# Moving the bulk loads of a transformer block kernel to other points of its queue

### What is the reference?

```python
u = rms_norm(h, norm_mix[l])
proj = u @ w_in[l]
z_rwkv, c_q, c_kv, k_rope, gate_a, gate_b = _split(proj, IN_SIZES)
...
y_a = rwkv7_branch(...)          # recurrence over 1,024 tokens, then @ w_o_rwkv
y_b = mla_branch(...)            # causal attention, 8 heads, then @ w_o_mla
merged = jax.nn.sigmoid(gate_a) * y_a + jax.nn.sigmoid(gate_b) * y_b
h = h + merged @ w_out[l]
f = rms_norm(h, norm_ffn[l]) @ w_ff_up[l]
h = h + jnp.square(jax.nn.relu(f)) @ w_ff_down[l]
return rms_norm(h, norm_final)
```

### What does the change do?

The computation and the bytes loaded stay the same. `wo_mla` and the two rows `lnw` and `lnb` are issued ahead of the stores of the inverted blocks, once half of the attention scores are made. The first gate block waits for the four G products, the second for the four X21 products. `wout` goes as eight loads of 512 KB, two beside each gate block from the fourth to the seventh. `wo` goes as two loads of 1 MB after the last gate block. The first feed-forward block waits for the first y product, and the third is issued behind the second.

```diff
+                sp.wait_ge(s_sc, NH // 2)
+                sp.dma_start(wo_mla[:], a["w_o_mla"]).then_inc(s_wo, 16)
+                sp.wait_ge(s_ev, EV["qT"] + 1)
+                sp.dma_start(lnw[:], a["ln_w"].partition_broadcast(P)).then_inc(s_ln, 16)
+                sp.dma_start(lnb[:], a["ln_b"].partition_broadcast(P)).then_inc(s_ln, 16)
+
                 sp.wait_ge(s_xd, 1)
                 sp.dma_start(x11_dram[:]...)
...
                 load_blocks(1, s_x22l)
                 sp.wait_ge(s_q1, INVERSE_ZEROED)
                 load_blocks(0, s_x11l)
-                sp.wait_ge(s_sc, NH // 2)
-                sp.dma_start(wo_mla[:], a["w_o_mla"]).then_inc(s_wo, 16)
-                sp.wait_ge(s_ev, EV["qT"] + 1)
-                sp.dma_start(lnw[:], ...); sp.dma_start(lnb[:], ...)
                 sp.wait_ge(s_pv, NH)
...
+                sp.wait_ge(s_gm[0], 4)
                 for n in range(2 * GATES):
-                    if n == GATE_SLOTS - 1:
+                    if n == 1:
                         sp.wait_ge(s_gm[1], 4)
                     if n >= GATE_SLOTS:
                         sp.wait_ge(s_gh, G_PIECES * (n - GATE_SLOTS + 1))
                     sp.dma_start(wgate[n % GATE_SLOTS][:], a["w_gate"][n]).then_inc(s_gw[n % GATE_SLOTS], 16)
-                    if n == 1:
-                        sp.wait_ge(s_wo, 16)
-                        sp.dma_start(wo[:], a["w_o_rwkv"]).then_inc(s_wo, 16)
-                    if n == 6:
-                        sp.wait_ge(s_tk, NT)
-                        sp.wait_ge(s_as, NT // 2)
+
+                    k = n - GATE_SLOTS
+                    if 0 <= k < KD // 2:
+                        sp.wait_ge(s_tk, 2 * (k + 1))
+                        sp.wait_ge(s_as, k + 1)
                         for j in range(2):
-                            sp.dma_start(wout[j][:], a["w_out"][:, j * KD // 2:(j + 1) * KD // 2, :]).then_inc(s_wout, 16)
-                sp.wait_ge(s_gh, G_PIECES * 6)
+                            sp.dma_start(wout[j][:, k, :], a["w_out"][:, j * KD // 2 + k, :]).then_inc(s_wout, 16)
+                for j in range(2):
+                    sp.wait_ge(s_gh, G_PIECES * (2 * GATES - 3 + j))
+                    sp.dma_start(wo[:, j * RC // 2:(j + 1) * RC // 2, :], a["w_o_rwkv"][:, ...]).then_inc(s_wo, 16)
                 sp.dma_start(xown[:], a["x_own"]).then_inc(s_late, 16)
                 sp.dma_start(nfin[:], a["norm_final"].partition_broadcast(P)).then_inc(s_late, 16)
                 sp.wait_ge(s_tk, 2 * NT)
                 sp.wait_ge(s_as, NT)
+                sp.wait_ge(s_ym, 1)
                 load_ff(0)
-                sp.wait_ge(s_xp, NC)
-                load_ff(2)
                 sp.wait_ge(s_gh, 2 * GATES * G_PIECES)
                 load_ff(1)
+                load_ff(2)
                 sp.wait_ge(s_ym, 2)
                 sp.wait_ge(s_bv, 1)
                 load_ff(3)
...
-                pe.wait_ge(s_wo, 32)
+                pe.wait_ge(s_wo, 48)
...
-                pe.wait_ge(s_wout, 32)
+                pe.wait_ge(s_wout, 16 * KD)
```

More of the change, by code:

```diff
@@ L503, in _ @@
                 load_blocks(0, s_x11l)
-                sp.wait_ge(s_sc, NH // 2)
-                sp.dma_start(wo_mla[:], a["w_o_mla"]).then_inc(s_wo, 16)
-                sp.wait_ge(s_ev, EV["qT"] + 1)
-                sp.dma_start(lnw[:], a["ln_w"].partition_broadcast(P)).then_inc(s_ln, 16)
-                sp.dma_start(lnb[:], a["ln_b"].partition_broadcast(P)).then_inc(s_ln, 16)
                 sp.wait_ge(s_pv, NH)
@@ L519, in _ @@
                     sp.dma_start(wgate[n % GATE_SLOTS][:], a["w_gate"][n]).then_inc(s_gw[n % GATE_SLOTS], 16)
-                    if n == 1:
-                        sp.wait_ge(s_wo, 16)
-                        sp.dma_start(wo[:], a["w_o_rwkv"]).then_inc(s_wo, 16)
-                    if n == 6:
-                        sp.wait_ge(s_tk, NT)
-                        sp.wait_ge(s_as, NT // 2)
+                    k = n - GATE_SLOTS
+                    if 0 <= k < KD // 2:
+                        sp.wait_ge(s_tk, 2 * (k + 1))
+                        sp.wait_ge(s_as, k + 1)
                         for j in range(2):
-                            sp.dma_start(wout[j][:], a["w_out"][:, j * KD // 2:(j + 1) * KD // 2, :]).then_inc(s_wout, 16)
-                sp.wait_ge(s_gh, G_PIECES * 6)
+                            sp.dma_start(wout[j][:, k, :], a["w_out"][:, j * KD // 2 + k, :]).then_inc(s_wout, 16)
+                for j in range(2):
+                    sp.wait_ge(s_gh, G_PIECES * (2 * GATES - 3 + j))
+                    sp.dma_start(wo[:, j * RC // 2:(j + 1) * RC // 2, :], a["w_o_rwkv"][:, j * RC // 2:(j + 1) * RC // 2, :]).then_inc(s_wo, 16)
                 sp.dma_start(xown[:], a["x_own"]).then_inc(s_late, 16)
```

### Where does the old version spend its time?

How to read it: one execution, slowest core, us unless ns; L and a number is a source line. 1 busy time by engine, 2 the same in 40 slices (tenths; PEclk the granted TensorE clock), 3 DMA queues, 4 the chain that set the end, 5 groups by cost and what they waited for, 6 DMA issues and landing times.

```text
span 501.6 us, 8994 instructions; the slowest of 8 cores (492.4 to 501.6 us)
## 1 busy us (share of the span) xinstructions
PE 455.3 (91%) x3794; PEld 325.4 (65%) x3794; DVE 316.3 (63%) x492; ACT 277.3 (55%) x376; POOL 73.9 (15%) x60
## 2 busy tenths in 40 slices
PE   0999999999999989899749899989869999999995
PEld 0557777767766845477746677767644577777773
DVE  2997558585647479895312566543855679777742
ACT  4946664775669396544212665544225387666631
POOL 1001112111010000001001355444711000000000
PEclk9999999999999999999957999997988999999998
DMA  8911011131143496006795224394467589999501
GB/s 217 294 44 33 10 44 42 43 73 43 29 84 136 133 299 112 1 0 179 142 284 198 85 86 149 123 302 189 169 209 295 186 263 314 340 346 329 235 1 42
DMA packets 39563, 76.50 MB, mean 153 GB/s; under 512 B 30593, under 2 KB 30593, under 8 KB 35425
## 3 DMA queue, kind: packets, MB, share of 16 engines
q1 hardware_dynamic: 39522, 75.92, 49.4%
HBM read 71.33 MB, written 3.67 MB: 150 GB/s over the span
## 4 chain that ended last, share of the span: by engine, by line
PE 73%; DVE 12%; ACT 5%; issue 5%; DMA 4%; SPq 1%; DVEq 0%; ACTq 0%
PE bank L1359 18%; PE bank L1886 9%; PE bank L1864 6%; PE bank L1739 5%; PE bank L1869 3%; PE bank L1832 3%; PE bank L1693 2%; PE bank L1645 2%; DMA w_raw<-in_w_z 2%; PE bank L1807 2%; PE bank L1706 2%; PE bank L1629 2%; PE bank L1373 2%; DVE xs L432 2%; DVE xprod L430 2%
## 5 line engine op out<-in xcount | busy, mean ns | idle before, releaser
L1359 PE MATMUL bank<-u_hi,w_hi 128*128 128x512 f32 x160 | 68.0, 425 | 11.6 <-DVE u_lo L976 11.6
L1282 DVE TENSOR_TENSOR ff_lo<-ff,ff_hi 128x1024 fp32r<-128x1024 f32 x56 | 64.9, 1220 | 13.5 <-ACT ff_hi L902 13.5
L902 ACT ACTIVATE ff_hi<-ff 128x1024 fp32r<-128x1024 f32 x56 | 54.7, 1048 | 22.1 <-PE bank L1886 16.2
L1359 PE MATMUL bank<-u_lo,w_hi 128*128 128x512 f32 x160 | 64.2, 401 | 0.0
L1359 PE MATMUL bank<-u_hi,w_lo 128*128 128x512 f32 x160 | 64.1, 400 | 0.0
L1359 PEld LDWEIGHTS bank<-u_hi,w_hi 128*128 128x128 f32 x160 | 30.8, 192 | 25.4 <-issue 18.9
L601 POOL TENSOR_TENSOR wgate_lo<-wgate,wgate_hi 128x512 fp32r<-128x512 f32 x24 | 31.7, 1333 | 33.0 <-ACT wgate_hi L845 33.0
L571 POOL TENSOR_TENSOR w_lo<-w_raw,w_hi 128x1024 fp32r<-128x1024 f32 x8 | 19.6, 2448 | 114.3 <-ACT w_hi L634 114.3
L1359 PEld LDWEIGHTS bank<-u_hi,w_lo 128*128 128x128 f32 x160 | 30.9, 193 | 7.9 <-issue 1.4
L1359 PEld LDWEIGHTS bank<-u_lo,w_hi 128*128 128x128 f32 x160 | 30.7, 192 | 7.3
L1864 PE MATMUL bank<-ff_hi,hT_hi 128*128 128x512 f32 x64 | 25.9, 405 | 0.5 <-ACT hT_hi L928 0.5
(11 more groups left out here) (301 smaller groups left out, 994.5 us busy)
## 6 DMA issues: line engine op xcount, KB each, us to landing
ff<-in_w_ff_up SPq DMA_DIRECT2D x8, 2048.0 KB, 12.9
ff<-in_w_ff_down SPq DMA_DIRECT2D x8, 2048.0 KB, 13.1
wgate<-in_w_gate SPq DMA_DIRECT2D x8, 1024.0 KB, 6.5
w_raw<-in_w_z SPq DMA_DIRECT2D x10, 512.0 KB, 4.5
xT<-in_xT SPq DMA_DIRECT2D x8, 512.0 KB, 10.7
wout<-in_w_out SPq DMA_DIRECT2D x2, 2048.0 KB, 17.0
own_slot<-in_w_own SPq DMA_DIRECT2D x3, 1024.0 KB, 6.6
wo_mla<-in_w_o_mla SPq DMA_DIRECT2D x1, 2048.0 KB, 13.4
```

The source lines that it names most:

```text
L902: nc.scalar.activation(ff_hi[n % FF_HIS][:, piece], ff[n % FF_SLOTS][:, piece], ACT.Copy).then_inc(s_wh, 1)
L1282: nc.vector.tensor_tensor(ff_lo[n % FF_SLOTS][:, piece], ff[n % FF_SLOTS][:, piece], ff_hi[n % FF_HIS][:, piece].bitcast(F32), ALU.subtrac ...
L1359: ins = mm(ps[2 * b + g], st[b][:, k, :], mv[:, k, t], start=(k == 0 and m == 0), stop=(k == KD - 1 and m == 2))
```

### What were the times without the change?

| what | value |
|---|---|
| time of three runs | 504.1, 514.0 and 555.69 us, median 514.0 |
| profiled execution, its own time | 503.41 us |
| its span, slowest core (core 6) | 501.6 us |
| spans of the eight cores | 492.4 to 501.6 us |
| mean granted TensorE clock of the cores | 0.962 to 0.975 |
| TensorE busy (core 6) | 455.3 us, 91% |
| VectorE, ScalarE busy | 316.3 us (63%), 277.3 us (55%) |
| mean DMA rate | 153 GB/s, 76.50 MB |

### Did it help?

The kernel now needs 1.7% less time.

| | before | changed |
|---|---|---|
| median of the runs | 509.05 us (504.04 to 555.69, 4 runs) | 495.57 us (494.28 to 495.73, 4 runs) |
| ratio to before | 1 | 0.9833, 95% interval 0.9802 to 0.9864 |
| span of the slowest core in the profile | 501.6 us | 493.7 us |
| spans of the eight cores | 492.4 to 501.6 us | 485.6 to 493.7 us |

The change saves 1.7%, some 8.5 us of 504.

The account below looks back on a forecast made before the run. The prediction took TensorE (91% busy) to bound the kernel. Savings of 12.5 us, 2.3 plus 3.0 us and some 1 us, summed as 17 to 19, less 3 us charged, left 16: from 504.1 to 488 us, range 481 to 500.

Parts of the forecast that it names:

- The step that failed: Block products: without the loads, 256 G products need 4.5 us, freeing 11.0; `wo_mla` products return 1.9; 12.5 us kept.
- The second term: Recurrence: with `wout` in 512 KB slices, the stop ending its burst and the low clock vanish, 2.3 plus 3.0 us.
- The third term: End of the recurrence: the first feed-forward load no longer meets it, saving some 1 us.
- The charge of 3 us: After y: feed-forward blocks queue up together and ScalarE splits the first before evacuating `merged`, costing 3 us.

### Why was the prediction wrong?

The forecast was 488 us, range 481 to 500: 16 us less than 504.1. The direction was right, and 495.57 us lies in the range. The size was too large by almost half: a ratio of 0.9833 is 8.5 us.

**Main cause of the outcome.** The change takes the bulk loads from under the block products of the inverse (32x32 matrix products, the first 256 records of which are called the G products here; each product leaves two records). TensorE's stops there, in which it waits for nothing that the profile names, shrink from 7.8 to 2.7 us in the mean of the eight cores, and the stretch from the first of these products to the last `wo_mla` product shrinks from 30.3 to 24.3 us. That is 6.0 of the 6.3 us that the mean core gains. With this part of the change alone the kernel took 0.9888 of the time before. With 2 MB of loads put back under the products, all else as changed, the stops grew again from 2.7 to 4.6 us. What the loads delay is the next packet of instructions: it started 5.4 us after the end of the first stop before the change, 1.5 us after it in the changed kernel, 3.9 us with the 2 MB put back (means of the cores). Its transfer did not grow: 0.9 to 1.3 us before, 0.9 to 2.2 in the changed kernel.

**The step that failed: without the loads, the G products run on at the rate of the first 104 records, at the full clock (12.5 us gained with the `wo_mla` products behind them).** The step took both stops and the low clock for consequences of a full DMA. Measured were 6.0 us (7.6 us on core 6, from which the 12.5 were read, 31.4 to 23.8). In the changed kernel TensorE still stops for 1.65 and 1.20 us with the DMA share at 0.00 (core 3), and the clock still falls to 0.50 on all eight cores. The bulk loads only made longer what is there without them. The instruction queue of the page shows 30 packets in 0.49 MB, 16 KB each; most stops stand 128 matrix records and their 128 weight loads apart, and these records take 17 ns each at the full clock, 2.2 us in all. All 81 stops counted in six kernels end 1.1 to 1.9 us after such a packet has landed. When four larger products were spread between them, every stop went and the clock stayed at 1.00 on all cores: the stretch took 21.1 us in place of 24.3, with 3.6 us more work. With the same four products ahead of the run it took 24.5 us, and the stop that was left stood at the same place in the instruction stream. So the changed kernel's 24.3 us are 17 of work, 2.7 of stops and 4.6 of low clock, and the last two are what the forecast had counted as saved. The forecast read the rate of the first 104 records as one that can be kept; it is the rate of work whose instructions are already there. No row names the supply of instructions as what TensorE waits for; the spacing, the packets and the spread products together show it. (Two other kernels with the same loads here as the changed one took 22.3 and 23.5 us, so the 24.3 and its parts hold to about 1 us.)

The Trainium skill, "Runtime: NRT & Kernel Launch", section "Instruction fetch mechanics", says that engines fetch instructions in blocks of 16 KiB, 256 of them, ahead of use, and that crossing a block is mostly hidden. The spacing of the stops agrees with the block; that it is hidden does not hold in this run of small products, where it shows as 0.6 to 2.1 us in the changed kernel, mostly with the DMA idle, and as up to 5.3 us behind bulk loads.

**The clock was put down to the stops alone.** With three waits of 0.89 us forced among the spread products the clock never left 1.00; in an unbroken run of the small ones it fell to 0.50 behind a stop of only 0.38 us. Longer stops do go with a fall outside such a run: before the change two cores lost the clock at stops of 2.0 and 2.6 us behind six larger records and 87 small ones. The Trainium skill, "TensorE: Matmul & The Clock Gate", section "HAM oscillation — how this bites in real kernels", describes the fall as what waits for data do to short bursts of work, in an example with waits of 3 to 5 us. Waits of 0.89 us, three of them, did not do it here; where the clock fell among the G products, an unbroken run of them stood before it, with a stop in it or behind it. Whether such a run would lose the clock without any stop is not shown, and one core kept it with a stop of 0.80 us after 224 records.

**The second term: `wout` in slices gives 5.3 us.** It was 1.3 us in the recurrence of the mean core, and about 1.6 over eight profiles (79.5 us in the three kernels with whole loads, 77.9 in the five with slices). That the slices take the stop away held in the main: with whole loads put back, stops of 0.9 to 2.0 us returned on all eight cores. The size was read from one core, whose stop of 2.31 us was the longest of the eight and was followed by 6 us at half clock; and beside the slices, at a DMA share of 0.90, three cores still stop for 1.8 to 2.8 us at an earlier step.

**The third term: 1 us at the end of the recurrence, as the first feed-forward load moves away.** It gave nothing. The stop there is 2.2 us in both kernels: TensorE waits for a copy `s` on VectorE, which is busy spreading the state. In the changed kernel it is there at a DMA share of 0.00, as the window of core 3 shows:

```profile
348.50:350.70 2.20, 0.06 (x3) 0.00 (x0) 2.15 (x3) 0.00 (x0) 2.12 (x3) 0.99 0.00 0
```

**The charge of 3 us for the later feed-forward loads.** Nothing was given back. From the first product with `wo` to the first with `wout` the mean is 10.9 us in both kernels, from there to the feed-forward layer 14.7 in both, and the layer takes 102.0 in both. ScalarE comes to the first block late enough not to wait for it: in the timeline of core 3 of the changed kernel it starts at once behind the gate's sigmoid, and takes the 3.88 us that it took before.

```profile
371.61 0.60 ACT L873 ACTIVATE gate_b<-bank 128x512 f32<-128x512 f32 x1
372.11 3.88 ACT L905 ACTIVATE ff_hi<-ff 128x1024 fp32r<-128x1024 f32 x4
376.28 0.60 ACT L924 ACTIVATE mT<-bank 128x512 f32<-128x512 f32 x1 [0.28 <-PE bank L1820]
```

So the sum of 12.5 + 5.3 + 1 - 3 became 6.0 + 1.3 + 0 - 0, less 0.9 us by which the other stages came out longer, 0.7 of it ahead of the first instruction that the change moves. That the sum still left the time inside the stated range is the width of the range, not the sum.

### What carries over to other kernels?

A long run of very small matrix products can outrun its own instructions: look for stops without a named cause at a constant number of records, hold their ends against the packets of the instruction queue, and price a neighbouring load by how much it lengthens them, not by their whole length. Before a stop is counted as saved, find one instance of it in the trace where the suspected cause is absent, and take the mean of all cores, since these stops range from 1.9 to 4.2 us between the cores of one execution. Larger products set between the small ones hid the supply and kept the clock; where some are due anyway, that is the place for them, though only added ones were tried here.

### What did the runs show of the hardware that was not expected?

- TensorE stops for up to 2.1 us with the DMA share at 0.00, in runs of 32x32 products of 17 ns a record; four products of 0.9 us each, spread, remove the stops on all eight cores.
- Such a stop ends 1.1 to 1.9 us after a 16 KB packet of the instruction queue has landed (81 of 81 stops). Bulk loads delay the start of that packet (5.4 us after TensorE went on, against 1.5 without them), not its transfer (0.9 to 1.3 us, against 0.9 to 2.2).
- The granted clock fell from 1.00 to 0.50 within such a run on all eight cores of the changed kernel, and behind a stop of 0.38 us in one core of another kernel; each fall in the block products came during or after a stop. It stayed at 1.00 with larger products between, even with 2.7 us of waits.
- The block products, with three larger products among them, take 20.2 to 20.3 us on each of the eight cores once the stops are gone, where they took 23.0 to 26.7 with them: the variation between the cores was the stops and the clock, not the work.
